# Expert stages: gated values turned amid the third down product, residual added to three return banks before the last pass

## What was changed

In the pass behind the loop, the third down product is done in two halves (two chunks each), with the turn of the fourth expert's gated values between them; since the product still reads `hid_h` and `hid_l` then, the turned values go to the first half of `now_h` and `now_l`, where the tokens were. Three of the four return banks are cleared and get their residual ahead of that pass instead of behind it; the fourth, bank 1, which the pass itself uses, gets its residual before the last tile's results are added to the first tokens.

```diff
--- before.py
+++ after.py
@@ -515,8 +515,15 @@
         MIX = [[bank[0], bank[1]], [bank[2], bank[7]]]
         MIX1 = [[bank[2], bank[1]], [bank[0], bank[7]]]
         FFN = [[bank[6], bank[7]], [bank[3], bank[1]]]
+        EARLY_ROWS = [(0, 0), (0, 1), (1, 0)]
         SPLITS = {n: i for i, n in enumerate(["mix", "conv", "merged", "ffn", "final", "silu",
                                               "kvq", "at_out"])}
+
+        def hid_pair(e, more):
+
+            if e == 3 and not more:
+                return now_h[:, 0:4, :], now_l[:, 0:4, :]
+            return hid_h, hid_l
 
         def unit_bank(unit):
             return bank[unit % UNIT_BANKS]
@@ -1162,13 +1169,16 @@
                                                         diag[rows_, i, k, :], glu[rows_, k, i:i + T],
                                                         start=(i < 2), stop=(i >= PE_TAPS - 2))
                             last.then_inc(diag_used, 1)
+            def clear_bank(out):
+
+                nc.tensor.matmul(out[:, :], zeros[:, :], zeros[:, :].unsqueeze(1).broadcast_to([P, 4, P]),
+                                 start=True, stop=False, skip_group_check=True)
+
             def clear_rows(banks):
 
                 for tt in range(TT):
                     for c in range(2):
-                        nc.tensor.matmul(banks[tt][c][:, :], zeros[:, :],
-                                         zeros[:, :].unsqueeze(1).broadcast_to([P, 4, P]),
-                                         start=True, stop=False, skip_group_check=True)
+                        clear_bank(banks[tt][c])
 
             def add_rows(out, src, factor, tt, c):
 
@@ -1221,14 +1231,16 @@
                 x0, q = 2 * C0[f"moe{layer}"] + 4, p + 5 * layer
                 n0 = q * 4 + 1
 
-                def down_(e, at):
-                    pe.wait_ge(hid_done, n0 + e + 1)
-                    if e == 0:
-                        pe.wait_ge(y_done, q + 1)
-                    for i in range(4):
+                def down_(e, at, part=range(4)):
+                    hidden = hid_pair(e, more)
+                    if 0 in part:
+                        pe.wait_ge(hid_done, n0 + e + 1)
+                        if e == 0:
+                            pe.wait_ge(y_done, q + 1)
+                    for i in part:
                         w = arrived(x0 + at + i, p, PASS)
                         for c in range(2):
-                            last = three(bank[4 + c][:, :], [v[:, i, :] for v in (hid_h, hid_l)],
+                            last = three(bank[4 + c][:, :], [v[:, i, :] for v in hidden],
                                          [v[:, c * HALF:(c + 1) * HALF] for v in w],
                                          e + i == 0, e == 3 and i == 3)
                         last.then_inc(half_done, 1)
@@ -1247,8 +1259,13 @@
                     if e == 1:
                         flip(0)
                     up_(layer, p, e, 1, 12 * e - 4)
-                    down_(e - 1, 12 * e)
-                    flip(e)
+                    if more or e < 3:
+                        down_(e - 1, 12 * e)
+                        flip(e)
+                    else:
+                        down_(e - 1, 12 * e, range(0, 2))
+                        flip(e)
+                        down_(e - 1, 12 * e, range(2, 4))
                 if more:
                     pe.wait_ge(xg_ready, q + 2)
                     up_(layer, p, 4, 0, 40)
@@ -1335,6 +1352,10 @@
                 pe.wait_ge(xg_ready, 5 * layer + 1)
                 with pe.Fori(0, 3) as p:
                     one_pass(layer, p, True)
+                pe.wait_ge(row_copied, layer + 1)
+                for tt, c in EARLY_ROWS:
+                    clear_bank(FFN[tt][c])
+                    add_rows(FFN[tt][c], h, alpha_i[:, :], tt, c)
                 one_pass(layer, 3, False)
                 pe.wait_ge(picks_ready, layer + 1)
 
@@ -1371,15 +1394,14 @@
                     pe.sem_inc(half_done, PASS)
                     pe.sem_inc(t_done, 4)
                     pe.sem_inc(fifth_t, 1)
-                    clear_rows(FFN)
+                    clear_bank(FFN[1][1])
 
                 for tt in range(TT):
-                    for c in range(2):
-                        add_rows(FFN[tt][c], h, alpha_i[:, :], tt, c)
                     for i in range(4):
                         if tt == 0 and i == 0:
                             pe.wait_ge(y_done, 5 * layer + 4)
                         if tt == 0 and i == 3:
+                            add_rows(FFN[1][1], h, alpha_i[:, :], 1, 1)
                             pe.wait_ge(y_done, 5 * (layer + 1) + 1)
                         for c in range(2):
                             last = back(i, tt, c, stop=(i == 3))
@@ -1946,7 +1968,8 @@
 
                 def flipped(e):
                     sc.wait_ge(t_done, n0 + e)
-                    act_(hid_h, bank[2][:, :], ACT.Copy).then_inc(hid_hi, 1)
+                    act_(hid_pair(e, more)[0], bank[2][:, :].rearrange("p (f s) -> p f s", f=4), ACT.Copy)\
+                        .then_inc(hid_hi, 1)
 
                 split(0)
                 split(1)
@@ -2779,8 +2802,9 @@
 
                     def flipped(e):
                         ve.wait_ge(hid_hi, n0 + e)
-                        vx.tensor_tensor(hid_l, bank[2][:, :].rearrange("p (f s) -> p f s", f=4),
-                                         hid_h.bitcast(F32), ALU.subtract).then_inc(hid_done, 1)
+                        hi, lo = hid_pair(e, more)
+                        vx.tensor_tensor(lo, bank[2][:, :].rearrange("p (f s) -> p f s", f=4),
+                                         hi.bitcast(F32), ALU.subtract).then_inc(hid_done, 1)
 
                     split(0)
                     split(1)
```

## The computation

```
gates = sum(one_hot(e_idx, 16) * w[..., None], axis=1)     # two experts of one group per token
def step(acc, ew):
    g_e, wg_e, wu_e, wd_e = ew
    h = silu(x2 @ wg_e) * (x2 @ wu_e)
    return acc + (h @ wd_e) * g_e[:, None]
...
x = layer_norm(ALPHA * x + ffn, ln_ffn_g[l], ln_ffn_b[l])
```

## Where the time went without the edit

| what | us |
|---|---|
| median of 3 runs | 2117.82 |
| profiled execution, its own time | 2115.83 |
| its span in the trace | 2113.7 |
| TensorE matmul busy | 2051.7 (97%) |
| VectorE busy | 1577.3 (75%) |
| ScalarE busy | 1266.3 (60%) |
| start to start of two 128x512 matmuls of a down product | 0.23 (0.43 for some 3 us behind the idle stretch) |
| VectorE on the first tokens' rows behind the last stage | 2100.70 to 2105.22 |
| second tokens' sums begin there | 2106.15 |

### Its profile

How to read it: one execution, slowest core, us unless ns; L and a number is a source line. 1 busy time by engine, 2 the same in 40 slices (tenths; PEclk the granted TensorE clock), 3 DMA queues, 4 the chain that set the end, 5 groups by cost and what they waited for, 6 DMA issues and landing times. The chain is left out here.

```text
span 2113.7 us, 37026 instructions
## 1 busy us (share of the span) xinstructions
PE 2051.7 (97%) x13134; PEld 1815.7 (86%) x13134; DVE 1577.3 (75%) x2309; ACT 1266.3 (60%) x1898; POOL 56.0 (3%) x56
## 2 busy tenths in 40 slices
PE   6999999999999999999999998999999999999998
PEld 6999997999999999888888887788887897788886
DVE  3665566689987888555556597599998586799996
ACT  3334565444567777444444534588887575688884
POOL 1000000000000000000004000100000000100000
PEclk8999999999999999999999999999999999999999
DMA  7554444455554444555555531399998542599994
GB/s 187 179 169 161 139 131 164 155 174 185 179 169 140 140 141 135 194 191 196 190 196 190 199 127 65 111 349 374 364 372 326 189 139 74 203 366 374 374 370 170
DMA packets 119669, 435.89 MB, mean 206 GB/s; under 512 B 13757, under 2 KB 13901, under 8 KB 119040
## 3 DMA queue, kind: packets, MB, share of 16 engines
q1 hardware_dynamic: 117504, 426.37, 57.4%
q0 software_dynamic: 2048, 7.93, 1.6%
HBM read 430.57 MB, written 3.67 MB: 205 GB/s over the span
## 5 line engine op out<-in xcount | busy, mean ns | idle before, releaser
L568 ACT ACTIVATE wh<-ring 128x1024 fp32r<-128x1024 f32 x808 | 852.7, 1060 | 524.4 <-PE bank L864 477.2
L574 DVE TENSOR_TENSOR lows<-ring,wh 128x1024 fp32r<-128x1024 f32 x368 | 453.8, 1237 | 286.6 <-ACT wh L568 285.2
L862 PE MATMUL bank<-xh,wh 128*128 128x256 f32 x1984 | 572.3, 288 | 17.1 <-DVE lows L574 14.8
L574 DVE TENSOR_TENSOR wl<-ring,wh 128x1024 fp32r<-128x1024 f32 x440 | 529.8, 1224 | 77.6 <-ACT wh L568 61.1
L863 PE MATMUL bank<-xl,wh 128*128 128x256 f32 x1984 | 561.2, 283 | 0.0
L864 PE MATMUL bank<-xh,lows 128*128 128x256 f32 x1728 | 489.7, 283 | 0.0
L862 PEld LDWEIGHTS bank<-xh,wh 128*128 128x128 f32 x1984 | 380.2, 192 | 24.1 <-issue 19.3
L863 PEld LDWEIGHTS bank<-xl,wh 128*128 128x128 f32 x1984 | 380.6, 192 | 2.4 <-issue 2.4
L864 PEld LDWEIGHTS bank<-xh,lows 128*128 128x128 f32 x1728 | 332.2, 192 | 0.0
L862 PE MATMUL bank<-wh,xh 128*128 128x512 f32 (+1 forms) x736 | 271.2, 369 | 6.5 <-DVE lows L574 2.2
L864 PE MATMUL bank<-wh,xl 128*128 128x512 f32 (+1 forms) x736 | 269.4, 366 | 0.0
(11 more groups left out here) (344 smaller groups left out, 2461.1 us busy)
## 6 DMA issues: line engine op xcount, KB each, us to landing
ring<-in_weights SPq DMA_DIRECT2D x808, 512.0 KB, 4.1
bias_rows<-big POOLq DMA_DIRECT2D x1, 1536.0 KB, 36.7
h<-in_x SPq DMA_DIRECT2D x2, 512.0 KB, 4.4
big<-in_keys POOLq DMA_DIRECT2D x1, 1024.0 KB, 5.0
kept_h<-h POOLq DMA_DIRECT2D x1, 1024.0 KB, 4.1
h<-kept_h POOLq DMA_DIRECT2D x1, 1024.0 KB, 5.3
pre_t<-in_last POOLq DMA_DIRECT2D x1, 1024.0 KB, 4.9
att_t<-bias_rows POOLq DMA_DIRECT2D x8, 128.0 KB, 2.4
```

What stands on the lines that cost most here:

```text
L568: nc.scalar.activation(hi, ring[:, x % RING, :], ACT.Copy).then_inc(hi_ready, 1)
L574: nc.vector.tensor_tensor(lo, ring[:, x % RING, :], hi.bitcast(F32), ALU.subtract)\
L862: nc.tensor.matmul(out, w[0], x[0], start=start, stop=False, **kw)
```

## On the chip

New time over old: 1.0036, so close to no change.

| what | before | after |
|---|---|---|
| median, us | 2119.32 (7 runs, 2114.24 to 2121.45) | 2126.90 (7 runs, 2118.86 to 2130.03) |
| profiled execution, its own time | 2115.83 | 2124.54 |
| its span | 2113.7 | 2122.3 |
| TensorE matmul busy | 2051.7 | 2054.8 |
| VectorE / ScalarE busy | 1577.3 / 1266.3 | 1576.9 / 1266.0 |

The ratio of after to before is 1.0036, 95% interval 1.0023 to 1.0049, so the change costs 7.6 us (4.9 to 10.4).

What follows compares the result with a forecast made beforehand. TensorE, 97% busy, was taken to bound the place where the change acts. 2117.8 + 2.2 (turn) + 2.6 (first stage's end) + 0.8 (kernel's end) = 2123.4 us, 8 in 10 between 2117 and 2128.

Steps and rivals of the forecast that it cites:

- The turn: Third down product of each stage's last pass: TensorE waits 0.5 us, turns for 0.6 us; 1.1 us a stage, 2.2 both.
- low clock behind the wait: TensorE behind the wait in the last pass: low clock could add a little; no size was given.
- The residual: Three clears and three banks, about 3.4 us, added ahead of a last pass without slack, taken away behind it.
- 2.6 + 0.8 us of it lost: First stage's end: second tokens' sums only 0.8 us sooner, 2.6 lost; kernel's end: VectorE needs 4.5 us, 0.8 lost.
- The strongest way to the other side: Both stages: product's second half covers the 2.6 us wait, 1.4 us of halved clock goes too; about 2113 us.

## Review

### Why the prediction was right, and where its terms were off

The forecast was 2123.4 us from a median of 2117.8, 5.6 us more, with 8 in 10 between 2117 and 2128; measured were 2126.90 against 2119.32, 7.6 us more (4.9 to 10.4). The ratio, 0.36% slower, lies past the 0.3% that had been given 0.40, where staying within 0.3% had 0.55.

Main cause. The fourth down product of each stage's last pass waits for ScalarE and VectorE, which handle the turned values behind the last two weight splits; the last split's slot comes free only when the third down product ends. Turning in the middle of that product cannot shorten this wait and makes the product end later. The turn alone, with the residual in its old place, cost 4.9 us (2.1 to 7.6) of the 7.6; the idle time before the fourth product was 3.07 us in place of 2.63, after 0.33 us of new idle time before the turn. Letting ScalarE and VectorE handle the turned values before the last two splits, with the rest of the change as it is, took the 3.07 us to zero and the kernel to 2114.87 us, 0.54% under the changed kernel by the two ratios to before and 0.18% (0.05 to 0.31%) under the one before.

The turn, forecast 1.1 us a stage. Its mechanism was right in both stages: from the third expert's turn to the start of the fourth product it is 20.18 us in three of the four stages traced of the kernel before (20.53 in the other), and 21.17 us in both stages of the turn alone, 1.0 us more. A stage's end is counted here from a fixed turn in the loop before its last pass to the next stage's first product, or to the end of the kernel. In the second stage it grew by 0.98 us with the turn alone (99.05 against 98.07, the mean of two traces of before). In the first stage it grew by 3.4 us (101.37 against 97.94). This is the term that was mis-sized. Of the 3.4 us, 0.8 are the way to the fourth product, 1.5 are one more stretch of half clock, and 1.2 are a longer gap where TensorE branches behind the last pass (2.87 us against 0.93 and 2.42), which may be chance, as that gap differs between the two traces of before by more than this. The forecast said that low clock behind the wait "could add a little" and put it at nothing. Each half-clock stretch costs about 1.6 us (eight matmuls 0.43 us apart in place of 0.23). The kernel before has one in the first stage's end in both of its traces, the changed kernel (both traces) and the turn alone have two. With the turned values handled first there is none up to the stage's end, but one right behind it, from about 1656.2. That the longer waits bring the second stretch is likely from three traces against two, and not shown beyond that. The granted clock in the changed kernel's windows (start:end, length, busy time with matmuls, granted clock, DMA share, GB/s), where 0.50 is 1.2 GHz and 1.00 is 2.4 GHz:

```profile
1635.00:1637.00 2.00, 0.00 (x0) 1.00 0.00 0
1639.00:1641.00 2.00, 2.00 (x7) 0.50 0.55 170
1645.00:1647.00 2.00, 0.08 (x1) 1.00 0.93 342
1649.00:1651.00 2.00, 2.00 (x6) 0.50 0.02 6
```

Twice TensorE stands idle (1635 to 1637, 1645 to 1647) and twice the granted clock is halved when it works again. The Trainium skill, in "TensorE: Matmul & The Clock Gate", Part 1, says that the array runs at half rate after idling until it has been busy again, and that where the switch falls differs from run to run. The traces agree on the second: the one stretch of the kernel before lay in the fourth product in one trace (from 1635.6) and behind the branch in the other (about 1643 to 1647). On the first they agree in most cases and not in all: the fourth product of the other trace followed 3.0 us of idle time at full clock.

The residual, forecast 3.4 us moved and 2.6 + 0.8 us of it lost: the move itself makes the last pass start 3.36 us later in every trace, and it is paid in full where it goes, since TensorE has no slack ahead of the last pass. In the second stage 0.85 us were lost with the residual alone (98.92 against 98.07), as forecast. In the first stage 1.3 us were (99.24 against 97.94), half of the 2.6. The mechanism was right: with VectorE's four weight splits behind that stage cut to an eighth of their columns, 1.5 us came back with TensorE's work unchanged. What was too large is the size. It was read from a trace with 0.93 us at the branch; a second trace of the kernel before has 2.42 us there and the half clock behind it, and in it VectorE idles 2.41 us for TensorE before the second tokens' sums, where the forecast read 0.77 us. The more TensorE holds there, the more of the moved work comes back. The residual alone cost 2.1 us (0 to 4.2) as timed.

So the two misses point in opposite directions: about 2.3 us too little for the turn and 1.3 us too much for the residual in the first stage. That the sum came as near as it did is in part luck. The ends of both stages together grew by 3.5 and 2.0 us, 5.5 us by the means of two traces each. In the first stage the parts alone, 3.4 and 1.3 us, add up to more than the whole, 3.5, because they are not independent. Behind the gap, with a half-clock stretch there, it is 19.12 us before (second trace) and with the turn alone, and 15.68 and 15.55 us in the changed kernel: 3.5 us, all of the moved work, came back. Without such a stretch it is 17.46 us before (first trace) and 14.97 us with the residual alone: 2.5 us came back.

The rest up to 7.6 us is not settled. In the changed kernel the way from the last attention product to the second stage's first turn was 62.0 and 61.0 us, in the kernel before 58.5 in both traces, with the turn alone 58.5, and 59.6 to 61.9 in the three other kernels with the residual moved; the difference lies in where half clock falls among the small products and fillers there. The same filler group of eleven matmuls takes 2.53 or 4.85 us, and it took 4.85 once in the kernel before too, in the first stage. Whether the change shifts this, or it is chance over few traces, no run here tells apart. The traced executions of the changed kernel, 2124.54 and 2122.5 us, were both quicker than its median, with a mean granted clock of 0.986 and 0.988; its seven timed runs have a median of 0.984, the 25 runs of the kernel before that stand beside the experiments 0.988. By an estimate from these and the span, 0.004 of 2122 us or some 8 us more of full clock were withheld in a usual run of the changed kernel, part of it while TensorE was idle anyway.

The strongest way to the other side was that the second half of the product would cover the wait, for about 2113 us. It did not happen because of the order of the splits, and with the order changed it did: 2114.87 us.

### What to carry to other kernels

Before a producer is moved ahead to hide a wait, follow the wait back through the order of each engine that it passes: here the copy stood behind a split that needed a slot which the covering work itself freed. Work moved ahead on an engine without slack is paid in full at once, and comes back only as far as the next engine can use it. A short new idle stretch on TensorE is to be priced with the half clock that can follow it (1.6 us a stretch here), and counted over more than one trace.

### What the runs showed of the hardware

- The gap of TensorE at the branch behind the first stage's last pass was 0.93, 2.42, 2.52, 3.17, 2.87, 2.46, 1.75 and 1.76 us in eight traces, and between 0.45 and 0.67 us in seven of the eight at the same branch in the second stage (1.54 in the other). The kernel before alone has 0.93 and 2.42.
- The end of that gap goes with a transfer. By the DMA records of the eight traces, a 16 KB transfer on the instruction queue (q8 of the page) ended 1.62 to 1.90 us before the first product behind the first stage's branch (1.83 us in both traces of the kernel before), however long the gap was, and 1.83 us before it where the second stage's gap was 1.54 us. In the seven other traces of the second stage it ended 1.82 to 3.43 us before that product. What sets the transfer off, and whether it serves TensorE, no run here shows.
- Half clock follows an idle stretch of 2.6 to 3.1 us before the fourth product in most cases and not in all: it fell within 1.5 us of the product's start in 12 of 14 stages traced with that wait. It did not in the first stage of the second trace of the kernel before (3.0 us idle) and in the second stage of one with the residual alone moved (2.63 us idle). After 1.76 us at the branch there was none when the 3.07 us ahead of it were gone, but one fell some 17 us later, after idle stretches of 2.03, 1.25 and 0.91 us.
- The fourth product took 7.3 to 7.4 us with a whole stretch of half clock in it and 5.9 us without.
- The moved work cost the same in every trace: three clears and three banks of four plain float32 products of 128x128, 3.25 us by starts, and the turn behind them came 3.36 us later.
